# Attention stages with sums kept in PSUM, four-tile key pieces, and key copies of the second mixer on ScalarE

### What is the reference?

```python
def nsa_attend(q, gates, q_pos, blocks, win, w_pos):
    ...
    p_c = masked_softmax(jnp.einsum('bqghd,bngd->bqghn', q, kc) * scale, mask_c)
    o_c = jnp.einsum('bqghn,bngd->bqghd', p_c.astype(vc.dtype), vc)
    ...
    o_s = jnp.einsum('bqghn,bgqnd->bqghd', p_s.astype(v_g.dtype), v_g)
    ...
    o_w = jnp.einsum('bqghk,bkgd->bqghd', p_w.astype(vw.dtype), vw)
    return gates[..., 0:1] * o_c + gates[..., 1:2] * o_s + gates[..., 2:3] * o_w

def diff_attend(q, q_pos, kv, k_pos, lam):
    ...
    s = jnp.einsum('bqgrmd,bkgmd->bgrmqk', q, k) * HEAD_DIM ** -0.5
    p = masked_softmax(s, k_pos[None, :] <= q_pos[:, None])
    a = (p[:, :, :, 0] - lam * p[:, :, :, 1]).astype(v.dtype)
    return jnp.einsum('bgrqk,bkgd->bqgrd', a, v)
```

### What does the change do?

In the first mixer the compressed branch no longer runs ahead of the tasks: its softmax weights, transposes and products are spread over the first tasks, and its products go into the value sums of the second branch. Two weight splits of VectorE move from before the stage into tasks 0 and 2. The cache scores of the first eight pages and all block sums accumulate in one PSUM bank that is set to zero once and copied once. In the second mixer all cache scores accumulate in a PSUM bank, a piece is four key tiles with a bank of its own, ScalarE copies it, and the probabilities are combined in two operations without being normalised first. The token stores move from ScalarE's queue to that of the sync engine, ahead of the third cache page.

```diff
-        PIECES = {"nsa": 2, "diff": 4}
-        PLACES = {"nsa": (1, 3), "diff": (0, 1, 2, 3)}
+        PIECES = {"nsa": 2, "diff": 2}
+        PLACES = {"nsa": (1, 3), "diff": (1, 3)}
+        KEY_BANK = {"nsa": 7, "diff": 5}
+        SUMS = {"nsa": 5, "diff": 7}
+        PT_BANK = {"nsa": 7, "diff": 6}
...
                     act.wait_ge(cmp_shifted, 1)
                     nc.scalar.activation(cmp_e[:, :, :, :], cmp_s[:, :, :, :], ACT.Exp, scale=SCALE).then_inc(cmp_exp, 1)
-                    act.wait_ge(cmp_pt_done, 1)
-                    nc.scalar.activation(cmp_pt[:, :, :].rearrange("p a b -> p (a b)"), ps[:, 7, 0:2 * P],
-                                         ACT.Copy).then_inc(cmp_pt_copied, 1)
-                    act.wait_ge(cmp_out, 1)
-                    nc.scalar.activation(z_prompt[:, :, :].rearrange("p a b -> p (a b)"),
-                                         ps[:, 0:4, :].rearrange("p a b -> p (a b)"), ACT.Copy).then_inc(cmp_added, 1)
...
+                def key_piece(n, where):
+
+                    piece = piece_at(kind, n, where)
+                    if piece is None or kind == "nsa":
+                        return
+                    m = piece0[kind] + piece
+                    act.wait_ge(cache_turned, m + 1)
+                    nc.scalar.activation(kt_dec[kind][:, m % 2, :, :].rearrange("p a k -> p (a k)"),
+                                         ps[:, KEY_BANK[kind], :], ACT.Copy).then_inc(cache_keys, 1)
+
...
                 for n in range(len(tasks) + 1):
+                    key_piece(n, 1)
                     if n < len(tasks):
...
+                    key_piece(n, 3)
                 rounds = ROUNDS[kind]
                 if kind == "nsa":
...
-                        mix().then_inc(at_mixed, 1)
+                        mix().then_inc(at_mixed, 2)
                     else:
                         step(V.tensor_scalar(cf[:, 2:4], cf[:, 2:4], lam, -1.0, ALU.mult, ALU.mult))
-                        step(mix())
-                        V.tensor_tensor(maps[:, 0:2, :], maps[:, 0:2, :], maps[:, 2:4, :], ALU.add).then_inc(at_mixed, 1)
+                        step(V.tensor_tensor(cf[:, 2:4], cf[:, 2:4], esum[:, m % 4, 0:2], ALU.mult))
+                        for a in range(2):
+                            V.scalar_tensor_tensor(out=maps[:, a, :], in0=maps[:, 2 + a, :], scalar=cf[:, 2 + a:3 + a],
+                                                   in1=maps[:, a, :], op0=ALU.mult, op1=ALU.add).then_inc(at_mixed, 1)
...
                     m = p0 + piece
-                    dve.wait_ge(cache_turned, m + 1)
-                    if piece:
+                    if kind == "nsa":
+                        dve.wait_ge(cache_turned, m + 1)
+                    if kind == "nsa" and piece > 2 * DEC:
                         add_scores(piece - 1)
-                    V.tensor_copy(kt_dec[:, m % 2, :, :].rearrange("p a k -> p (a k)"), ps[:, 7, 0:2 * P])\
-                        .then_inc(cache_keys, 1)
+                    if kind == "nsa" and (n, where) == CMP_AT:
+                        V.tensor_copy(cmp_pt[:, :, :].rearrange("p t q -> p (t q)"), ps[:, 7, 256:512])\
+                            .then_inc(cmp_pt_copied, 1)
+                    if kind == "nsa":
+                        V.tensor_copy(kt_dec[kind][:, m % 2, :, :].rearrange("p a k -> p (a k)"), ps[:, 7, 0:2 * P])\
+                            .then_inc(cache_keys, 1)
 
...
-                    copy_piece(n, 0)
                     if n < len(tasks):
                         task_max(n)
                     copy_piece(n, 1)
-                    if kind == "nsa" and 1 <= n <= DEC:
-
-                        dve.wait_ge(cache_summed, n)
-                        if n > 1:
-                            dve.wait_ge(blocks_added, n - 1)
-                        flat = kc_rows[:, :, :].rearrange("p g c -> p (g c)")
-                        (V.tensor_copy(flat, ps[:, 6, 256:512]) if n == 1 else
-                         V.tensor_tensor(flat, ps[:, 6, 256:512], flat, ALU.add)).then_inc(blocks_added, 1)
-                    copy_piece(n, 2)
+                    if kind == "nsa" and n == 1:
+                        cmp_weights()
+                    if kind == "nsa" and n in (0, 2):
+                        split_to(s.outs[0].unit0 + 1 + n // 2)
+                    if kind == "nsa" and n == DEC:
+
+                        dve.wait_ge(cache_summed, DEC)
+                        dve.wait_ge(cache_scored, 2 * DEC)
+                        V.tensor_copy(kc_rows[:, :, :].rearrange("p g c -> p (g c)"), ps[:, SUMS[kind], 0:256])\
+                            .then_inc(sums_kept, 1)
+                        V.tensor_copy(s_rows[:, 0, :], ps[:, SUMS[kind], 256:512]).then_inc(sums_kept, 1)
...
                     if n >= 2:
                         task_add(n - 2)
                     copy_piece(n, 3)
                     if kind == "nsa" and n < DEC:
                         compress(s.cache0 + n)
-                add_scores(PIECES[kind] * len(tasks) - 1)
+                if kind == "nsa":
+                    add_scores(PIECES[kind] * len(tasks) - 1)
 
...
+                    form_lam()
...
                     for g in s.ins[1:]:
-                        if g.kind == "gate":
-                            drain(s, g)
-                        split_to(g.end + 2)
                         if g.kind != "gate":
-                            drain(s, g)
+                            split_to(g.end + 2)
+                        drain(s, g)
                 if s.cache_units:
                     attend(s)
...
                     mm.then_inc(cmp_scores, 1)
-                    pe.wait_ge(cmp_probs, 1)
-                    pe.wait_ge(gates_tanh, 2)
-                    for qt in range(2):
-                        mm = TR(ps[:, 7, P * qt:P * qt + P], cmp_e[:, qt, :, :].rearrange("p h n -> p (h n)"), ident[:, :])
-                    mm.then_inc(cmp_pt_done, 1)
-                    pe.wait_ge(cmp_pt_copied, 1)
-                    pe.wait_ge(cmp_vals, 1)
-                    for c in range(NC):
-                        mm = MM(ps[:, c // 2, 256 * (c % 2):256 * (c % 2) + 256],
-                                vc_diag[:, 2 * c:2 * c + 2, :].rearrange("p h d -> p (h d)"),
-                                cmp_pt[:, :, :].rearrange("p t q -> p (t q)"), start=True, stop=True,
-                                skip_group_check=True)
-                    mm.then_inc(cmp_out, 1)
-                    pe.wait_ge(cmp_added, 1)
                     pe.wait_ge(keys_odd, 2)
...
+                    if kind == "nsa" and br == 1:
+
+                        pe.wait_ge(cmp_pt_copied, 1)
+                        for a in range(2):
+                            c = 2 * g + a
+                            MM(ps[:, 6, P * a:P * a + P], vc_diag[:, 2 * c:2 * c + 2, :].rearrange("p h d -> p (h d)"),
+                               cmp_pt[:, qt, :], start=(a == 0), stop=False, skip_group_check=True)
...
                     for i, (kt, e) in enumerate(tiles):
                         j = n * (b % 2) + e
-                        mm = MM(ps[32 * quad:32 * quad + 32, 7, 256 + P * kt:256 + P * kt + P],
-                                q_wide[kind][:, quad, 32 * j:32 * j + 32], kt_dec[:, (p0 + piece) % 2, i, :],
-                                start=(i == 0), stop=(i == 1), skip_group_check=True)
+                        alone = kind == "nsa" and u >= DEC
+                        bank, col = (7, 256 + P * kt) if alone else (SUMS[kind], (256 if kind == "nsa" else 0) + P * kt)
+                        mm = MM(ps[32 * quad:32 * quad + 32, bank, col:col + P],
+                                q_wide[kind][:, quad, 32 * j:32 * j + 32], kt_dec[kind][:, (p0 + piece) % 2, i, :],
+                                start=(alone and i == 0), stop=(i == n - 1), skip_group_check=True)
                     mm.then_inc(cache_scored, 1)
...
+                    if kind == "nsa" and (n, where) == CMP_AT:
+                        pe.wait_ge(cmp_probs, 1)
+                        for qt in range(2):
+                            TR(ps[:, 7, 256 + P * qt:256 + P * qt + P],
+                               cmp_e[:, qt, :, :].rearrange("p h n -> p (h n)"), ident[:, :])
                     turn_piece(piece)
...
-                        mm = MM(ps[32 * i:32 * i + 32, 6, 256:512], block_strip[:, 28 - 4 * b:60 - 4 * b],
+                        mm = MM(ps[32 * i:32 * i + 32, SUMS[kind], 0:256], block_strip[:, 28 - 4 * b:60 - 4 * b],
                                 prod_dec[:, kt, 2 * pair:2 * pair + 2, :].rearrange("p g c -> p (g c)"),
-                                start=True, stop=True, skip_group_check=True)
+                                start=False, stop=(b == DEC - 1), skip_group_check=True)
                     mm.then_inc(cache_summed, 1)
 
+                MM(ps[:, SUMS[kind], :], ident_b[0:64, :], ident_b[0:64, 64:128].unsqueeze(1).broadcast_to([64, 8, 64]),
```

(121 more changed lines are left out.)

31 lines of the change are left out of this document (5 added, 26 removed).

### What did one profiled run look like?

One profiled execution on the slowest core, in us unless ns is written; L12 is line 12 of the kernel. 1 busy time (PEld: TensorE's weight loads), 2 busy tenths in 40 slices (PEclk: granted clock), 3 DMA queues, 4 the chain that ended last, 5 costly groups with the idle time before them and its releaser, 6 DMA issues.

```text
span 2279.8 us, 42005 instructions
## 1 busy us (share of the span) xinstructions
PE 2171.8 (95%) x17523; PEld 2074.8 (91%) x17523; DVE 1453.1 (64%) x1703; ACT 941.3 (41%) x1111; POOL 149.7 (7%) x166
## 2 busy tenths in 40 slices
PE   7999999999999979899999999769999999999997
PEld 6999999999999945699999999459999999999997
DVE  5764977646665558476557646656765765677663
ACT  3443354434444325344344444324444444434432
POOL 3000110001001000010010001001001000101000
PEclk9999999999999979899999999989999999999999
DMA  6555446554553533345546554423564555454550
GB/s 212 184 180 172 148 153 192 178 200 147 185 194 122 174 130 111 139 155 179 202 140 192 176 194 155 142 73 114 186 206 143 185 181 182 136 186 148 184 194 29
DMA packets 286122, 370.78 MB, mean 163 GB/s; under 512 B 12247, under 2 KB 212360, under 8 KB 285924
## 3 DMA queue, kind: packets, MB, share of 16 engines
q1 hardware_dynamic: 282378, 364.57, 48.5%
q10 hardware_dynamic: 3610, 4.28, 0.5%
HBM read 364.87 MB, written 8.11 MB: 164 GB/s over the span
## 4 chain that ended last, share of the span: by engine, by line
PE 46%; issue 9%; DVE 7%; ACT 1%; POOL 1%; POOLq 0%; DVEq 0%; ACTq 0%
PE ps L1368 13%; PE ps L1370 13%; PE ps L1369 13%; PE ps L1590 1%; DVE probs L1117 1%; DVE kt_dec L1170 1%; PE ps L1423 1%; PE ps L1427 1%; PE ps L1424 1%; DVE y L1342 1%; PE ps L1580 1%; DVE x L1348 1%; PE ps L1547 1%; PE ps L1376 1%; DVE small L1103 0%
## 5 line engine op out<-in xcount | busy, mean ns | idle before, releaser
L855 DVE TENSOR_TENSOR w_low_ring<-wstage,w_high_ring 128x2048 fp32r<-128x2048 f32 x332 | 728.6, 2229 | 263.5 <-ACT w_high_ring L625 184.3
L1368 PE MATMUL ps<-x_hi,w_high_ring 128*128 128x264 f32 x3112 | 889.4, 286 | 5.2 <-DVE w_low_ring L855 5.0
L1370 PE MATMUL ps<-x_hi,w_low_ring 128*128 128x264 f32 x3112 | 885.4, 285 | 0.0
L1369 PE MATMUL ps<-x_lo,w_high_ring 128*128 128x264 f32 x3112 | 884.3, 284 | 0.0
L1368 PEld LDWEIGHTS ps<-x_hi,w_high_ring 128*128 128x128 f32 x3112 | 587.1, 189 | 7.0 <-issue 6.2
L1369 PEld LDWEIGHTS ps<-x_lo,w_high_ring 128*128 128x128 f32 x3112 | 588.6, 189 | 0.0
L1370 PEld LDWEIGHTS ps<-x_hi,w_low_ring 128*128 128x128 f32 x3112 | 587.5, 189 | 0.0
L1368 PE MATMUL ps<-h_hi,w_high_ring 128*128 128x264 f32 x1664 | 475.3, 286 | 4.1 <-issue 4.1
L1370 PE MATMUL ps<-h_hi,w_low_ring 128*128 128x264 f32 x1664 | 475.4, 286 | 0.0
L1369 PE MATMUL ps<-h_lo,w_high_ring 128*128 128x264 f32 x1664 | 474.3, 285 | 0.0
L625 ACT ACTIVATE w_high_ring<-wstage 128x2048 fp32r<-128x2048 f32 (+2 forms) x172 | 306.9, 1816 | 300.0 <-PE ps L1370 288.2
(11 more groups left out here) (284 smaller groups left out, 1800.5 us busy)
## 6 DMA issues: line engine op xcount, KB each, us to landing
wstage<-in_ffn_w_in_dram SPq DMA_DIRECT2D x352, 512.0 KB, 5.1
wstage<-in_ffn_w_out_dram SPq DMA_DIRECT2D x160, 512.0 KB, 4.8
wstage<-in_conv_w_in_dram SPq DMA_DIRECT2D x48, 512.0 KB, 4.7
wstage<-in_nsa_w_in_dram SPq DMA_DIRECT2D x20, 512.0 KB, 4.9
wstage<-in_ffn_w_out_dram SPq DMA_DIRECT2D x32, 256.0 KB, 3.4
wstage<-in_conv_w_out_dram SPq DMA_DIRECT2D x16, 512.0 KB, 4.5
wstage<-in_cache_nsa_dram SPq DMA_DIRECT2D x16, 512.0 KB, 4.5
wstage<-in_diff_w_in_dram SPq DMA_DIRECT2D x16, 512.0 KB, 5.3
```

What stands on the lines that cost most here:

```text
L855: V.tensor_tensor(w_low_ring[:, u % RING, 0:n, 0:cols], wstage[:, stage_of["w", u] % RING, 0:n, 0:cols], w_high_ring[:, u % RING, 0:n, 0:c ...
L1368: MM(out, wh, hi, start=first, stop=False)
L1369: MM(out, wh, lo, start=False, stop=False)
L1370: return MM(out, wl, hi, start=False, stop=last)
```

### What were the times without the change?

| | |
|---|---|
| median of 3 runs | 2280.57 us (2277.29 to 2280.65) |
| profiled execution, time | 2281.48 us |
| its span | 2279.8 us |
| TensorE busy | 2171.8 us (95%) |
| VectorE busy | 1453.1 us (64%) |
| ScalarE busy | 941.3 us (41%) |
| cached keys scored (L1590), first mixer | first at 822.6, last at 921.4 us |
| cached keys scored (L1590), second mixer | first at 1432.6, last at 1500.5 us |

### Faster or slower?

Change in run time: -1.7%.

The changed kernel took 2239.06 us (median of 4 runs, 2236.30 to 2243.22) against 2279.14 us for the kernel before on the same chip (2277.29 to 2280.65). The ratio is 0.9825, with a 95% interval of 0.9809 to 0.9842: about 40 us less.

The account below looks back on a forecast made before the run. The two attention stages bound themselves, TensorE waiting on chains through VectorE and ScalarE. Savings of 16.6 + 1 + 20 + 1, about 39 us, gave a forecast of 2242 us, range 2230 to 2257.

Parts of the forecast that it names:

- The entry: First mixer before its first task: compressed scores run from about 796 to 803 and the task follows, 16.6 us saved.
- The first mixer's tasks: Splits, softmax weights and second-branch products move into the first eight tasks, block-sum and score additions leave: 0 to 2 us gained.
- two things that the prediction named: First mixer's first eight tasks: block-sum additions leave; cache pages waiting for delayed splits might starve tasks; not priced separately.
- the way to lose everything: Late third and fourth cache pages starve the first mixer's first tasks, clock drops to 1.2 GHz: about 2288 us.
- The second mixer's tasks: 32 round trips become 16, VectorE making none; eight tasks take 48 us against 68, 20 us saved.
- The limit named: Second mixer's tasks: ScalarE plus one TensorE round trip of 1.45 limits, 6.3 us per late task, about 5.6 early.
- The end of the second mixer: End of the second mixer's stage, with its row addition gone: about 1 us gained.

### Why was the prediction right?

The forecast was 2242 us in a range of 2230 to 2257; 2239.06 was measured.

The main cause of the 40 us is that two stretches of the attentions got shorter. In the traces the first mixer's entry (from the end of its projection to the first task) fell from 29.84 to 12.78 us and the second mixer's tasks from 72.19 to 49.20; these two are 40.0 us, and everything else in the attentions sums to 3.5 us the other way. In the entry TensorE waits 9.9 us less and is busy 7.2 us less, as work moved into the tasks; in the second mixer's tasks it waits 16.2 us less and is busy 6.8 us less.

That the total came within 3 us of the forecast is in part luck: 3.0 us more than forecast in the second mixer's tasks and a loss of 4.6 us that the forecast did not have nearly cancel.

**The entry, forecast at 16.6 us, gave 17.06, for the reason given.** The prediction let the compressed scores start once the token copies are done and the first task follow them directly. They ran from 796.86 to 803.08, where about 796 to 803 had been said. That the size fits so well is luck of this profile: the forecast kept 7 us for these scores, and four other kernels with the same first mixer ran them in 3.75 to 3.80 us at a higher granted clock and had entries of 10.1 to 10.4 us. Putting the compressed branch back ahead of the tasks made the kernel about 11 us slower again (some 5 us either way), its entry 23.56 us. Delaying the two weight splits did not pay as a whole: with the splits back in front the kernel took 2238.56 us, ratio 0.9815 with an interval that overlaps the changed kernel's. In the profiles the first mixer's entry, tasks and sample rounds together took 137.8 us with the splits in front and 141.2 to 145.8 us in the five kernels that delay them, so the delay looks like a loss of some 3 us or more, though one profile of each is thin evidence.

**The first mixer's tasks, forecast at 0 to 2 us gained, gave 0.06, as the sum of two things that the prediction named and did not price one by one.** TensorE lost its 8.5 us of waits for summed blocks and gained 6.8 us of waits for a cache page. That page's slot comes free only with the delayed split, and its wait is what the prediction put forward as the way to lose everything. With the splits put back in front the tasks fell from 103.99 to 97.27 us, so the starvation is real and costs 6.7 us. It did not hold all first tasks back: with 5.8 us it sits nearly all at one page.

**The second mixer's tasks, forecast at 48 us and 20 gained, took 49.20 and 23.0 were gained. The limit named is the one that the trace shows, but not all of what the change gained by was named.** The prediction compared 48 with a rounded 68 us, which it took from the first to the last cache score and not from the whole of the tasks. It said that ScalarE becomes the limit, with one round trip through TensorE in each step: 4.9 us of work and 1.45, so 6.3 us per late task and 5.6 per early one. In the changed kernel's trace ScalarE's chain closes in this way, with 4.34 us of work and a wait of 1.74 in each late step of 6.08, and early steps of 5.44. What it counted on for the gain was that the round trips are halved and that VectorE makes none of them; the sums in PSUM it credited only with 1 us behind the tasks. Kernels in which one part after another was put back, in the order from the last row of this table up, say what each was worth:

| second mixer's tasks | us | step | TensorE's wait for key copies, us |
|---|---|---|---|
| before | 72.19 | | 17.1 |
| cache scores summed in PSUM (and the keys' own bank, token stores on another queue) | 62.72 | -9.5 | 8.5 |
| and shorter mixing of the maps | 61.14 | -1.6 | 8.2 |
| and four-tile pieces, 16 round trips | 50.42 | -10.7 | 2.6 |
| and key copies on ScalarE (the change) | 49.20 | -1.2 | 3.4 |

The sums in PSUM took 32 row operations of 0.29 us off VectorE, between its key copies. The larger pieces halved the round trips, and about half of their 10.7 us is not waiting: in larger groups the same products keep TensorE busy 5.1 us less. That VectorE makes none of the copies was worth nothing that a step shows. With VectorE copying, a late step took 5.88 us, all of it TensorE's busy time, against 6.08 with ScalarE, so the two limits lie 0.2 us apart; the 1.2 us of the last row come from the end of the tasks. There the kernel in which VectorE copies waited 1.05 us longer for the last maps, and its granted clock over the last 8 us was 0.79, as in the rows above it, where the changed kernel had 1.00; whether the copying engine has a part in that was not isolated. The whole kernel took 2243.14 us with VectorE copying, ratio 0.9826 against 0.9825.

**The end of the second mixer, forecast at 1 us, gave 1.07.**

**One loss was not in the sum: the first mixer's sample rounds took 29.01 us instead of 24.37.** TensorE's work there is the same 321 matmuls, but the mean granted clock was 0.59 in place of 0.72, that is, more of the stretch at 1.2 GHz. First the kernel before, then the changed one:

```profile
923.66:948.03 24.37, 17.74 (x321) 14.07 (x321) 10.06 (x30) 4.81 (x13) 3.97 (x2) 0.72 0.30 109
```

```profile
907.40:936.41 29.01, 22.30 (x321) 18.11 (x321) 10.92 (x36) 4.81 (x13) 3.97 (x2) 0.59 0.22 83
```

The rounds of all seven kernels with the change in this part lay between 25.8 and 29.0 us at granted clocks of 0.67 to 0.59; so 1.5 to 4.6 us were given back there. What of the earlier work decides when the clock falls was not isolated and stays open. Without this loss the sum of the forecast would have been too small.

The changed kernel opens a bank for all its sums with one product by zeros, which took 0.60 us at the first mixer and 0.39 at the second. The Trainium skill, on the page "PSUM — Partial Sum Buffer", section "The four PSUM rules", says why one opening is shared: two sums that are open at once in the same bank and partition quadrant (32 partitions) cannot each start with the flag that clears, as the second would make the first lose its partial sum. No run here opens two, so none shows that loss; what the traces show is that the shared opening costs next to nothing beside the 9.5 us that came with it.

### What carries over to other kernels?

When engines in a pipeline hand work round and none is full, count the hand-overs on the chain before asking which engine makes a copy: here halving them gave 10.7 us, half of it because TensorE is busy for less time with the same products in larger groups, and leaving additions to PSUM gave about 9.5, while moving the copies to another engine made the steps no shorter. Work that the first task doesn't need can leave the entry of a stage, but look at what its place in program order released: a weight split that was put off also put off the transfer that reuses its slot. A sum that comes out as forecast, even with the right limit, does not say which part of a change carried it; put one part back at a time, and look in the trace whether a difference of a few us lies in the steps or in a stretch at a lower clock.

### What did the hardware show that was not expected?

The first mixer's entry, with the same instructions, took 12.78 us in the changed kernel's profile and 10.14 us in that of the kernel with VectorE's copies, which differs only in the second mixer. The 32 compressed products took 6.22 us in the one and 3.75 in the other; the granted clock over the entry was 0.78 and 1.00, so part of the first ran at 1.2 GHz. Three more kernels with the same first mixer had entries of 10.1 to 10.4 us. Single profiles of such a stage differ by this much.

```profile
790.63:803.41 12.78, 11.23 (x74) 10.48 (x74) 9.07 (x20) 4.73 (x11) 2.07 (x2) 0.78 0.22 76
```

```profile
789.22:799.36 10.14, 8.59 (x75) 7.91 (x76) 8.91 (x20) 4.74 (x11) 2.08 (x2) 1.00 0.01 2
```

A copy of 128x512 from PSUM took 611 ns on ScalarE and 687 ns on VectorE. The Trainium skill's page "VectorE: DVE Perf Modes", section "Specifications", has ScalarE placed closer to PSUM and VectorE closer to SBUF; the order of the two times agrees, though no run here tells placement from the engines' own speed.
